# The low parts of four summed weight blocks in one VectorE op instead of two

### What does this kernel compute?

```python
u = rmsnorm(h, norm_w[layer])
proj = jnp.einsum('btd,dc->btc', u, w_in[layer])
(a_q, a_f, a_i, a_g, c_b, c_c, c_h, c_g, g_a, g_b) = jnp.split(proj, split_points, axis=-1)
...
z_a = jnp.einsum('btc,cd->btd', y_a, w_branch_a[layer])
z_b = jnp.einsum('btc,cd->btd', y_b, w_branch_b[layer])
merged = (jax.nn.sigmoid(g_a + gate_bias[layer, 0]) * z_a
          + jax.nn.sigmoid(g_b + gate_bias[layer, 1]) * z_b)
h = h + jnp.einsum('btd,de->bte', merged, w_out[layer])
```

### Which lines change?

The two low-part ops of two blocks each (each after its own wait for ScalarE's high parts) become one op of four blocks, after the wait for ScalarE's second pair. It raises t_ready by two at its end. TensorE waits once, before the fourth product, for the value that it waited for before the sixth.

```diff
                 raw_lo(1, 2)
-                for m in range(2):
-                    dve.wait_ge(t_hi, sums_at + (2 * n_th + m + 1))
-                    for q, count, _ in runs(plan.off + n + 3 + 2 * m, 2):
-                        op = dve.tensor_tensor(QS[:, q:q + count, OW:2 * OW], QF[:, q:q + count, OW:2 * OW],
-                                               QS[:, q:q + count, 0:OW], ALU.subtract)
-                    op.then_inc(t_ready, 1)
+                dve.wait_ge(t_hi, sums_at + (2 * n_th + 2))
+                for q, count, _ in runs(plan.off + n + 3, 4):
+                    op = dve.tensor_tensor(QS[:, q:q + count, OW:2 * OW], QF[:, q:q + count, OW:2 * OW],
+                                           QS[:, q:q + count, 0:OW], ALU.subtract)
+                op.then_inc(t_ready, 2)
...
-                pe.wait_ge(t_ready, sums + (2 * n_th + 1))
+                pe.wait_ge(t_ready, sums + (2 * n_th + 2))
                 three(PS[1][:, 1, :], *s1, n + 3, start, stop).then_inc(block_used, 1)
                 three(PS[1][:, 0, :], *summed(1, j), n + 4, start, stop).then_inc(block_used, 1)
-                pe.wait_ge(t_ready, sums + (2 * n_th + 2))
                 three(PS[0][:, 1, :], *summed(0, j), n + 5, start, stop).then_inc(block_used, 1)
```

### What did one profiled run look like?

The page is one execution under the profiler, slowest core; times in us unless marked ns, Lnnn a source line. Parts: engine busy times, 40 slices in busy tenths (PEclk is TensorE's granted clock), DMA queues, the critical chain, the costliest instruction groups (busy, mean ns, idle before and its releaser), DMA issues.

```text
span 2841.7 us, 37792 instructions
## 1 busy us (share of the span) xinstructions
PE 2819.0 (99%) x12830; PEld 2336.1 (82%) x12830; DVE 2144.9 (75%) x2497; ACT 1403.1 (49%) x1604; POOL 7.7 (0%) x22
## 2 busy tenths in 40 slices
PE   9999999999999999999999999999999999999998
PEld 7888888888888888888887888888888888888886
DVE  6666766666667769999998687786868677886886
ACT  6443444344434445555555454454545455554554
POOL 1000000000000000000000000000000000000000
PEclk9999999999999999999999999999999999999999
DMA  7555555555555656666666666666666666766665
GB/s 242 186 176 168 177 177 170 177 170 177 170 177 172 201 184 204 199 203 202 200 202 197 210 218 203 208 212 199 214 201 215 203 213 208 239 207 228 219 216 202
DMA packets 417715, 564.51 MB, mean 199 GB/s; under 512 B 25825, under 2 KB 288594, under 8 KB 417618
## 3 DMA queue, kind: packets, MB, share of 16 engines
q1 hardware_dynamic: 417618, 563.25, 62.5%
HBM read 555.28 MB, written 7.86 MB: 198 GB/s over the span
## 4 chain that ended last, share of the span: by engine, by line
PE 97%; DVE 2%; DMA 0%; DVEq 0%; ACT 0%; issue 0%; SPq 0%; ACTq 0%
PE PS L1487 16%; PE PS L1489 16%; PE PS L1488 16%; PE QL L1628 12%; PE QL L1630 12%; PE QL L1629 12%; PE PS L1628 3%; PE PS L1630 3%; PE PS L1629 3%; PE QL L1532 2%; PE QL L1509 0%; DMA RP<-in_w_in 0%; DVEq L805 0%; DVE QS L826 0%; DMA XS<-in_x 0%; PE QL L1473 0%
## 5 line engine op out<-in xcount | busy, mean ns | idle before, releaser
L826 DVE TENSOR_TENSOR QS<-RP,QS 128x1024 fp32r<-128x1024 f32 x516 | 628.5, 1224 | 478.5 <-ACT QS L504 463.2
L504 ACT ACTIVATE QS<-RP 128x1024 fp32r<-128x1024 f32 x484 | 513.1, 1061 | 737.1 <-PE PS L1489 708.7
L1487 PE MATMUL PS<-QS,U 128*128 128x512 f32 x1532 | 606.7, 396 | 1.4 <-DVE QS L826 1.4
L1489 PE MATMUL PS<-QS,U 128*128 128x512 f32 x1532 | 597.2, 390 | 0.0
L1488 PE MATMUL PS<-QS,U 128*128 128x512 f32 x1532 | 596.3, 389 | 0.0
L1628 PE MATMUL QL<-QS,U 128*128 128x512 f32 x1394 | 543.1, 390 | 0.0
L1630 PE MATMUL QL<-QS,U 128*128 128x512 f32 x1394 | 542.5, 389 | 0.0
L1629 PE MATMUL QL<-QS,U 128*128 128x512 f32 x1394 | 542.3, 389 | 0.0
L624 ACT ACTIVATE QS<-QF 128x1024 fp32r<-128x1024 f32 (+1 forms) x238 | 233.9, 991 | 336.9 <-DVE QF L1173 225.5
L1489 PEld LDWEIGHTS PS<-QS,U 128*128 128x128 f32 x1532 | 287.5, 188 | 61.0
L1487 PEld LDWEIGHTS PS<-QS,U 128*128 128x128 f32 x1532 | 287.8, 188 | 59.0 <-DVE QS L826 1.7
(11 more groups left out here) (277 smaller groups left out, 2873.9 us busy)
## 6 DMA issues: line engine op xcount, KB each, us to landing
RP<-in_w_in SPq DMA_DIRECT2D x1024, 256.0 KB
RP<-in_w_in SPq DMA_DIRECT2D x256, 512.0 KB
RP<-in_w_out SPq DMA_DIRECT2D x128, 512.0 KB
RP<-in_w_branch_a SPq DMA_DIRECT2D x64, 512.0 KB
RP<-in_w_branch_b SPq DMA_DIRECT2D x64, 512.0 KB
XR<-in_x SPq DMA_DIRECT2D x16, 256.0 KB, 4.2
XS<-in_x SPq DMA_DIRECT2D x7, 512.0 KB, 6.1
merged_rows<-GA SPq DMA_DIRECT2D x7, 512.0 KB, 6.0
```

The source lines that it names most:

```text
L504: act.activation(WS[s][:, :, 0:OW], RAW[s][:, :, :], ACT.Copy).then_inc(hi_ready, 1)
L826: dve.tensor_tensor(WS[s][:, :, OW:2 * OW], RAW[s][:, :, :], WS[s][:, :, 0:OW], ALU.subtract).then_inc(lo_ready, 1)
L1487: pe.matmul(bank, top, w[:, k, 0:OW], start=at_k == 0, stop=False)
L1489: op = pe.matmul(bank, low, w[:, k, 0:OW], start=False, stop=at_k == n_tiles - 1)
```

### How long did it take before?

| | |
|---|---|
| time, median of 3 runs | 2843.81 us (2842.74 to 2845.77) |
| the profiled execution: its own time, the span | 2841.7 us |
| TensorE (PE) matmul busy | 2819.0 us, 99% |
| VectorE (DVE) busy | 2144.9 us, 75% |
| ScalarE (ACT) busy | 1403.1 us, 49% |
| granted TensorE clock | 9 tenths or more in every slice |
| DMA | 564.51 MB, mean 199 GB/s |
| chain of waits | PE 97%, DVE 2% |
| op that the change touches (L1195) | 238 instructions, 258.2 us busy |
| longest PE waits | 2.9 us and 2.7 us at the start, 2.7 us for DVE L826 in three, 1.9 us for DVE L1182 in two |

### What did the forecast say?

The prediction took TensorE, busy 99% of the span, to bound the kernel. VectorE's gain counted nothing; stalls in a third of 109 pairs, about 0.2 us each, added 7 us to 2843.8 us: forecast 2850 us, range 2843 to 2863.

### Faster or slower?

Change in run time: +0.67%.

The kernel takes 2862.61 us (median of 4 runs, 2861.65 to 2863.65) against 2843.27 us before, a ratio of 1.0067 (95% interval 1.0055 to 1.008): 19.3 us slower. The profiled execution spans 2859.9 us against 2841.7 us.

What follows compares the result with a forecast made beforehand.

Steps and rivals of the forecast that it cites:

- TensorE sets the time, and a gain on VectorE is worth nothing.: Whole kernel: TensorE is busy 99% of the span, so time moves only if TensorE begins to wait.
- The gate stage has about 0.2 us to spare and doesn't stall.: Gate stage: VectorE releases TensorE at 1793.48, weights are wanted at 1793.71; 0.23 us to spare, no stall.
- The other way that the forecast gave: All pairs: the spare 0.23 us is typical, the conv row an exception; time stays 2843.8 us; within 0.2% had 0.40.
- The conv stage stalls, as its row shows.: Conv stage: release at 1215.26 makes TensorE late by 0.40 us for the load and 0.17 for the matmul.
- A third of the 109 pairs stall by 0.2 us each, 7 us.: All 109 pairs: an estimate between the gate and conv rows, 7 us in all, nothing later giving it back.
- Rival: VectorE's wait for ScalarE is the cost.: Follow-up moving only VectorE's wait: that wait costs most of the 19 us, 2855 us or more; no chance given.
- Rival: each long op costs something.: Follow-up restoring two ops in 42 pairs: loss 0.17 us per pair, 67/109 of 19 us stays, 2855 us; no chance given.

### Why the kernel became slower, and where the forecast stood

The main cause: the change delays the release of the first two summed blocks. With two ops TensorE could start its fourth product when two blocks were done, 5.6 us after VectorE had begun the pair's sums (1084.68 to 1090.3 in one pair); with one op it waits for four, done 6.87 us after (1085.84 to 1092.71 in the same pair), 1.2 us later. Where VectorE comes late to a pair, TensorE stands still: 24 stalls of up to 1.17 us, 16.2 us in all, and 2.7 us at the matmuls right behind them. Of these 18.9 us, 2.7 us stand in place of stalls that the first gate product had before at another hand-over, so 16.2 of the 18.2 us by which the profiled spans differ are counted stall by stall. With the waits moved and VectorE's work left in two ops the kernel took 2863.1 us against 2843.4 us, the changed kernel 2862.6 us: the order of waits is all of the loss, and the long op none of it that these runs show.

- *TensorE sets the time, and a gain on VectorE is worth nothing.* Right. VectorE's low parts went from 258.2 to 251.2 us, and nothing of it shows in the time. The Trainium skill, "VectorE: DVE Perf Modes", section "The TRN2 errata — SBUF-src ops pay a fixed extra latency per instruction", has a single large op pay once what many small ones pay each; the trace agrees (2.29 us for 2048 columns, 2.35 us for two of 1024), but it is 0.06 us on an engine that was busy 75% of the span.
- *The gate stage has about 0.2 us to spare and doesn't stall.* Right: 49 pairs lost 0.15 us. VectorE started 0.15 us later than before, not 0.08, since ScalarE's hand-over to it took 0.10 us (1090.32 to 1090.42) and not the 0.04 us taken from VectorE's hand-over to ScalarE; the four blocks were ready 6.87 us after the start of the sums, and TensorE wanted its weights at 7.06 us. The other way that the forecast gave, that this margin is typical and nothing stalls at all, fails on the 24 stalls.
- *The conv stage stalls, as its row shows.* The stage was right, the pair was not. The conv pair that was read, whose load was forecast 0.40 us late, didn't stall in the changed kernel. VectorE was done 6.96 us after the start of the sums (1213.75 to 1220.71), nearly the 7.01 us that were forecast, but TensorE wanted the weights 7.02 us after it, where it had wanted them 6.61 us after it before; why it came later there stays open:

```profile
1218.35 2.36 DVE L1194 TENSOR_TENSOR QS<-QF,QS 128x1536 fp32r<-128x1536 f32 x2
...
1220.77 0.19 PEld L1627 LDWEIGHTS PS<-QS,U 128*128 128x128 f32 x1
```

  The stalls have two reasons that were not named. First, VectorE is behind where it has done a step of the convolution just ahead of a pair: with those multiply-adds left out ahead of the conv products' third pairs, their gaps of 0.60 to 0.76 us went to 0.01 us and less. For the fifth pairs, which lie behind the next step, the same is argued and not tested. Second, in the first pair of a conv product ScalarE copies the convolution's inputs between the two pairs of high parts. VectorE's one op waited 0.88 us for it in the first pair of the second product, and TensorE's matmul came 0.95 us late (0.79 us of it idle by the profile):

```profile
1155.13 2.36 DVE L1194 TENSOR_TENSOR QS<-QF,QS 128x1536 fp32r<-128x1536 f32 x2 [0.88 <-ACT QS L624]
...
1157.55 0.19 PEld L1627 LDWEIGHTS PS<-QS,U 128*128 128x128 f32 x1 [1.21 <-DVE QS L1194]
1157.55 0.50 PE L1627 MATMUL PS<-QS,U 128*128 128x512 f32 x1 [0.79 <-DVE QS L1194]
```

- *A third of the 109 pairs stall by 0.2 us each, 7 us.* This term was mis-sized, and it is why the forecast of 2850 us was 12.6 us low. Slower was the likeliest outcome given (0.57), but that 2862.6 us lay inside the range of 2843 to 2863 us, by 0.4 us, is luck: nothing in the sum led to a loss three times as large. 24 pairs stalled instead of 36, but by 0.68 us on average, and 0.11 us more at the next matmul. The 0.2 us lay between the gate pair with time to spare and the one conv pair whose load would have been 0.40 us late; 18 of the 24 stalls lie in the conv products and the first gate product behind a convolution step or at a product's start, and no such pair had been read. In two of the other six VectorE began the sums late because it had waited 1.5 us for weights from the DMA.
- *Rival: VectorE's wait for ScalarE is the cost.* With that wait alone moved the kernel took 2845.9 us, ratio 1.0008 (0.9999 to 1.0018); with TensorE's wait alone moved, 2852.9 us. The sum of the two, 2.4 and 9.4 us, is about 8 us short of the 19.7 us of both: the late start costs where the release of the first half can't absorb it. Two ops put back in the six first pairs alone won 4.3 us and cleared all six gaps.
- *Rival: each long op costs something.* With two ops back in the 42 pairs of the conv products and of the first gate product, and one op in the other 67, the kernel took 2847.1 us, 3.7 us over before; in proportion to the pairs it would be 11.9 us.

The Trainium skill, "Perfetto Trace Analysis", section "Optimizing Scalar/DVE Operations", says: "If Scalar/Vector aren't saturated, but are causing bubbles on other engines, breaking up instructions may allow work to be completed sooner." This case is that sentence backwards, and the runs agree: joining two ops on an engine that was busy 75% of the span made 24 bubbles on one busy 99%.

### What carries over to other kernels?

When two ops are joined into one, the price is not in the ops but in the first half's consumer: compare when it wants the first half with when the last part is now done, and do so for the pairs where the producer comes latest (behind side work, at the start of a product), not for a typical one. On a kernel that one engine bounds for 99% of the span such a stall adds its full length, unless it stands in place of one that was there before, and a shorter producer gives nothing back. A wait that moves on both sides of a hand-over can cost more than the two moves each cost alone.

### What did the runs show of the hardware?

- A hand-over from ScalarE to VectorE took 0.10 us (1090.32 to 1090.42), one from VectorE to TensorE 0.05 us (1092.71 to 1092.76), one from VectorE to ScalarE 0.04 us (1089.22 to 1089.26, by VectorE's op at 1088.53 of 0.69 us).
- A stall cost TensorE 0.11 us beyond the wait: the first matmul behind it starts with its own weight load and takes 0.50 us by the profile, and the second starts 0.33 us after it, where 0.23 us is usual. The granted clock stayed at 1.00 in the stages with the stalls.
